# Moving four of six modulation segments from the first stage into the projection, and loading the first expert tiles one stage earlier

### Which function is being tuned?

```python
mod = c_act @ w_ada[l] + b_ada[l]                     # c_act = silu(c), one row of 1024
shift1, scale1, gate1, shift2, scale2, gate2 = jnp.split(mod[:, None, :], 6, axis=-1)
h = rms_norm(x, norm_pre_mix[l]) * (1.0 + scale1) + shift1      # x: 1024 x 1024
proj = h @ w_in[l]                                    # lru 1024, z 2048, xbc 3072, dt 32, gates 2048
...
y_lru = rg_lru(causal_depthwise_conv(lru_x, ...), ...)
y_ssd = ssd_mixer(ssd_xbc, ssd_z, ssd_dt, ...)
merged = sigmoid(gate_lru) * (y_lru @ w_lru_out[l]) + sigmoid(gate_ssd) * (y_ssd @ w_ssd_out[l])
x = x + gate1 * rms_norm(merged @ w_o[l], norm_post_mix[l])
h = rms_norm(x, norm_pre_ffn[l]) * (1.0 + scale2) + shift2
y_ffn = peer_ffn(h, peer_wq[l], peer_sub_keys[l], peer_down[l], peer_up[l])   # 8 heads, 16 of 16384 experts each
x = x + gate2 * rms_norm(y_ffn, norm_post_ffn[l])
```

### What was edited?

The first stage makes the two segments of the first norm only (four pieces), reads c as a broadcast operand, takes the norm in pairs of row blocks, and leaves the low parts of `hT` to GpSimd. The dt weights, their split and the first two projection tiles are loaded in it. The other eight pieces are loaded into one buffer during the xbc tiles, summed over the eight row blocks on VectorE, and added over the partitions by one product with ones, some tiles later. The last head's choice of keys for block 0 moves from the queries stage to the down stage, whose first two tiles are loaded at the end of the queries stage; the up stage cuts two tiles ahead of its first fetch of rows. (`B_XBC` is 8, `B_Z` is 32.)

```diff
+ADA_EARLY, ADA_LATE = (0, 1), (3, 4, 2, 5)
...
-        h_full = m.sb(st, "h_full", [P, 2, TH])
+        h_full = m.sb(st, "h_full", [P, 4, TH])
...
+        PIECES = ((0, 0), (1, 0), (0, 1), (1, 1))
...
+                for t in range(TB // 2):
+                    load_x(t)
+                for n in range(len(PIECES)):
                     piece(n)
-                    for t in (2 * n, 2 * n + 1):
-                        sp.dma_start(x_in[:, t, :], inp["x"][0, t * P:(t + 1) * P, :]).then_inc(x_loaded[t // 2], 16)
-                for g, (seg, norm) in enumerate(((2, "norm_post_mix"), (5, "norm_post_ffn"))):
+                for t in range(TB // 2, TB):
+                    load_x(t)
+                sp.dma_start(dt_raw[:], inp["w_in"][0, :, COL_DT:COL_DT + SH].rearrange("(k p) n -> p k n", p=P)
+                             ).then_inc(dt_loaded, 16)
+                for i in range(2):
+                    sp.dma_start(keep["w_raw"][:, i], inp["w_in"][0, :, COL_LRU + i * P:COL_LRU + (i + 1) * P]
+                                 .rearrange("(k p) n -> p k n", p=P)).then_inc(keep["w_in_loaded"][i], 16)
+                sp.dma_start(keep["dt_bias"][:], inp["ssd_dt_bias"][0].partition_broadcast(P)).then_inc(late_loaded, 16)
+                for g, seg in enumerate((2, 5)):
                     sp.dma_start(gate_rows[:, g, :], inp["b_ada"][0, seg * D:(seg + 1) * D].partition_broadcast(P)
-                                 ).then_inc(row_vecs_loaded, 16)
-                    sp.dma_start(norm_rows[:, g, :], inp[norm][0].partition_broadcast(P)).then_inc(row_vecs_loaded, 16)
-                for n in range(FIRST, MOD_PIECES):
-                    piece(n)
+                                 ).then_inc(late_loaded, 16)
+                sp.wait_ge(late_loaded, 48)
...
+                for n in range(TURNS):
+                    half, k = divmod(n, KD)
+                    sl = slice(half * TH, (half + 1) * TH)
+                    pool.wait_ge(hi_ready, n + 1)
+                    pool.tensor_tensor(hT[1][:, k, sl], h_full[:, n % 4, :], hT[0][:, k, sl].bitcast(F32), ALU.subtract
+                                       ).then_inc(lo_ready, 1)
+                pool.wait_ge(dt_loaded, 16)
+                pool.tensor_copy(dt_hi[:], dt_raw[:]).then_inc(dt_hi_done, 1)
+                pool.wait_ge(dt_hi_done, 1)
+                pool.tensor_tensor(dt_lo[:], dt_raw[:], dt_hi[:].bitcast(F32), ALU.subtract).then_inc(dt_lo_done, 1)
...
+                squares(0)
+                squares(1)
+                for n in range(4):
+                    high(n)
+                squares(2)
+                for n in range(4, KD):
+                    high(n)
+                squares(3)
+                for n in range(KD, TURNS):
+                    high(n)
...
-                dve.wait_ge(mod_step, 16)
-                nw = VEC["norm_pre_ffn"]
-                dve.scalar_tensor_tensor(mod[:, 3, :], mod[:, 3, :], 1.0, cols[:, nw:nw + KD],
-                                         ALU.add, ALU.mult).then_inc(mult_ready, 1)
-
-                dve.wait_ge(piece_out, MOD_PIECES)
-                dve.tensor_tensor(gate_rows[:], gate_rows[:], norm_rows[:], ALU.mult).then_inc(rows_ready, 1)
+                for n in range(4):
+                    full(n)
+                scale(2)
+                for n in range(4, KD):
+                    full(n)
+                scale(3)
+                for n in range(KD, TURNS):
+                    full(n)
...
-                    pe.wait_ge(ada_loaded[n % 4], 16 * (n // 4 + 1))
-                    if n >= 4:
-                        pe.wait_ge(piece_out, n - 3)
+                    pe.wait_ge(ada_loaded[n], 16)
                     for k in range(KD):
-                        mm = pe.matmul(ps_r[n % 4][:], c_wide[:, k, :], w_ada[:, n % 4, k, :],
-                                       start=(k == 0), stop=(k == KD - 1))
+                        mm = pe.matmul(ps_r[n][:], c_cols[:, k:k + 1].to_broadcast([P, P]), w_ada[:, n, k, :], start=(k == 0), stop=(k == KD - 1))
                     mm.then_inc(piece_done, 1)
...
+        with ExitStack() as early:
+            ada = m.sb(early, "w_ada_late", [P, KD, TH])
+            norm_rows = m.sb(early, "norm_rows", [P, 2, D])
+            diag = m.sb(early, "mod_diag_late", [P, 4, P])
+            ada_sum = m.sb(early, "ada_sum", [P, TH])
...
                     def body(i, u):
+                        if isinstance(i, int) and i < 2:
+                            return
                         wait_from(sp, lo_done, i - 1)
                         sp.dma_start(w_raw[:, u], w_in(col, i)).then_inc(w_loaded[u], 16)
...
+                def load_ada(n):
+                    i, half = divmod(n, 2)
+                    at = ADA_LATE[i] * D + half * TH
+                    if n:
+                        sp.wait_ge(ada_step, n * KD)
+                    sp.dma_start(ada[:], inp["w_ada"][0, :, at:at + TH].rearrange("(k p) n -> p k n", p=P)
+                                 ).then_inc(ada_loaded, 16)
+
+                for g, name in enumerate(("norm_post_mix", "norm_post_ffn")):
+                    sp.dma_start(norm_rows[:, g, :], inp[name][0].partition_broadcast(P)).then_inc(norm_loaded, 16)
+                for i in range(B_XBC, B_Z):
+                    load(SEGMENTS[1][2])(i, i % 2)
+                    if (i - B_XBC) % 3 == 0:
+                        load_ada((i - B_XBC) // 3)
+                for lo, hi, col in SEGMENTS[2:]:
                     pairs(sp, lo, hi, load(col))
...
-                pairs(pool, B_XBC, B_Z, cut)
-                pool.wait_ge(small_loaded, 96)
+
+                for i in range(B_XBC, B_Z):
+                    cut(i, i % 2)
+                pool.wait_ge(small_loaded, 64)
+                pool.wait_ge(late_done, 2)
                 quads(pool, cut, lru)
...
-                pairs(pe, B_XBC, B_Z, tile)
+
+                def spread_ada(n):
+
+                    pe.wait_ge(ada_step, (n + 1) * KD)
+                    if n == 0:
+                        pe.wait_ge(acs_act, 2)
+                    if n >= 2:
+                        pe.wait_ge(ada_out, n - 1)
+                    pe.matmul(ps_g[:, n % 2, :], ones_, ada_sum[:], start=True, stop=True).then_inc(ada_mm, 1)
+
+                for i in range(B_XBC, B_Z):
+                    if i > B_XBC + 1 and (i - B_XBC) % 3 == 1:
+                        spread_ada((i - B_XBC) // 3 - 1)
+                    tile(i, i % 2)
+                spread_ada(2 * len(ADA_LATE) - 1)
+                pe.wait_ge(ada_out, 2 * len(ADA_LATE))
...
-                pairs(act, B_XBC, B_Z, lambda i, u: conv(i, u, 1))
+                for i in range(B_XBC, B_Z):
+                    conv(i, i % 2, 1)
+                act.wait_ge(late_done, 2)
...
-                conv(B_XBC, 0, 1)
-                conv(B_XBC + 1, 1, 1)
-                pairs(dve, B_XBC + 2, B_Z, lambda i, u: conv(i, u, 1))
+
+                def take_ada(n):
+
+                    i, half = divmod(n, 2)
+                    out = ps_g[:, n % 2, :]
+                    dve.wait_ge(ada_mm, n + 1)
+                    if i < 2:
+                        blocks = slice(half * 4, half * 4 + 4)
+                        if n:
+                            dve.wait_ge(mod_step, 2 * n)
+                        dve.tensor_tensor(diag[:], out.rearrange("p (a b) -> p a b", b=P),
+                                          ident[:].unsqueeze(1).to_broadcast([P, 4, P]), ALU.mult).then_inc(ada_out, 1)
+                        dve.wait_ge(ada_out, n + 1)
+                        dve.reduce_sum(mod[:, 2 + i, blocks], diag[:], axis=AX.X).then_inc(mod_step, 1)
+                        dve.wait_ge(mod_step, 2 * n + 1)
+                        at = ADA_LATE[i] * KD + half * 4
+                        dve.tensor_tensor(mod[:, 2 + i, blocks], mod[:, 2 + i, blocks], cols[:, at:at + 4], ALU.add
+                                          ).then_inc(mod_step, 1)
+                    else:
+                        part = gate_rows[:, i - 2, half * TH:(half + 1) * TH]
+                        dve.tensor_tensor(part, out, part, ALU.add).then_inc(ada_out, 1)
+
+                def add_ada(n, k):
+
+                    if k == 0:
+                        dve.wait_ge(ada_loaded, 16 * (n + 1))
+                    if n and k == 0:
+                        dve.wait_ge(ada_mm, n)
+                    if k == 0:
+                        dve.tensor_scalar(ada_sum[:], ada[:, k, :], c_cols[:, k:k + 1], None, ALU.mult).then_inc(ada_step, 1)
+                    else:
+                        dve.wait_ge(ada_step, n * KD + k)
+                        dve.scalar_tensor_tensor(ada_sum[:], ada[:, k, :], c_cols[:, k:k + 1], ada_sum[:], ALU.mult, ALU.add
+                                                  ).then_inc(ada_step, 1)
+
+                for i in range(B_XBC, B_Z):
+                    conv(i, i % 2, 1)
+                    n, third = divmod(i - B_XBC, 3)
+                    if n and third == 1:
```

(178 more changed lines are left out.)

13 lines of the change are left out of this document (removed).

### What did one profiled run look like?

The page is one execution under the profiler, slowest core; times in us unless marked ns, Lnnn a source line. Parts: engine busy times, 40 slices in busy tenths (PEclk is TensorE's granted clock), DMA queues, the critical chain, the costliest instruction groups (busy, mean ns, idle before and its releaser), DMA issues. The chain is left out here.

```text
span 4139.5 us, 58970 instructions
## 1 busy us (share of the span) xinstructions
PE 3899.4 (94%) x21728; PEld 3215.5 (78%) x21728; DVE 2544.7 (61%) x4787; ACT 1692.7 (41%) x3248; POOL 1793.9 (43%) x1275
## 2 busy tenths in 40 slices
PE   8899999989899969898999999999969999999998
PEld 4688888856677769888999899999947767777666
DVE  3455411148775326688999899987765555555555
ACT  2123343368422431126777777777512222222222
POOL 0333333359445112133333333345466666666664
PEclk9999999999999989999999999999989999999999
DMA  7222323358566332177888888899999989999997
GB/s 306 53 83 96 99 94 102 106 179 273 165 193 187 102 121 62 46 262 233 267 266 277 257 276 269 275 295 360 360 334 330 329 319 343 330 332 329 325 327 281
DMA packets 639576, 956.53 MB, mean 231 GB/s; under 512 B 198996, under 2 KB 416740, under 8 KB 638436
## 3 DMA queue, kind: packets, MB, share of 16 engines
q1 hardware_dynamic: 319492, 423.09, 31.2%
q0 software_dynamic: 110592, 402.70, 27.7%
q10 hardware_dynamic: 209248, 127.55, 9.9%
HBM read 807.33 MB, written 145.88 MB: 230 GB/s over the span
## 5 line engine op out<-in xcount | busy, mean ns | idle before, releaser
L1909 POOL DMA_INDIRECT down_rows<-in_peer_down_dram,row_ids x384 | 457.0, 1190 | 850.9 <-DVE row_u L2049 761.9
L1930 PE MATMUL p_u<-h2T_hi,downT_hi 128*128 128x320 f32 x2048 | 656.8, 321 | 11.4 <-ACT gelu_out L1980 11.4
L1930 PE MATMUL p_u<-h2T_lo,downT_hi 128*128 128x320 f32 x2048 | 636.8, 311 | 0.0
L1930 PE MATMUL p_u<-h2T_hi,downT_lo 128*128 128x320 f32 x2048 | 636.2, 311 | 0.0
L2049 DVE CUSTOM_DVE_ANT_0 gate_rows<-down_rows,x_tok_rows 128x1024 f32<-128x1024 f32 x384 | 469.2, 1222 | 86.1 <-DMA down_rows<-in_peer_down_dram,row_ids 69.2
L2205 POOL DMA_INDIRECT up_rows<-in_peer_up_dram,row_ids_turned x384 | 417.2, 1086 | 240.8 <-PE p_rows L2368 145.8
L2407 PE MATMUL p_y<-up_hi,coef_hi 128*128 128x512 f32 x1240 | 494.8, 399 | 1.1 <-DVE coef_lo L2302 1.1
L2407 PE MATMUL p_y<-up_lo,coef_hi 128*128 128x512 f32 x1240 | 485.5, 392 | 0.0
L2407 PE MATMUL p_y<-up_hi,coef_lo 128*128 128x512 f32 x1240 | 482.7, 389 | 0.0
L2312 DVE TENSOR_TENSOR y_acc<-p_y,y_acc 128x512 f32<-128x512 f32 x310 | 211.3, 690 | 372.9 <-PE p_y L2407 338.4
L517 PE MATMUL p<-hT_hi,w_hi 128*128 128x512 f32 x1024 | 405.1, 396 | 0.0
(11 more groups left out here) (351 smaller groups left out, 7918.6 us busy)
## 6 DMA issues: line engine op xcount, KB each, us to landing
down_raw<-in_peer_down_dram SPq DMA_DIRECT2D x128, 512.0 KB
up_raw<-in_peer_up_dram SPq DMA_DIRECT2D x128, 512.0 KB
scratch_gu<-gelu_out ACTq DMA_DIRECT2D x128, 320.0 KB
gelu_in<-scratch_gu SPq DMA_DIRECT2D x128, 320.0 KB
weights_in<-scratch_w SPq DMA_DIRECT2D x128, 320.0 KB
w_raw<-in_w_in_dram SPq DMA_DIRECT2D x64, 512.0 KB
w_ada_sb<-in_w_ada_dram SPq DMA_DIRECT2D x12, 2048.0 KB, 14.6
scratch_w<-weights_out ACTq DMA_DIRECT2D x40, 512.0 KB
```

The source lines that it names most:

```text
L1909: pool.indirect_dma_start(out=rows[:, c % RING, :], out_offset=None, in_=inp["peer_down"][0], in_offset=bass.IndirectOffsetOnAxis(ap=row_i ...
L1930: mm = pe.matmul(ps_u[half][:, 0:HD], d[:, n % 3, k, :], h2[h][:, k, half * HD:(half + 1) * HD], start=(j == 0), stop=(j == 3 * KD - 1))
```

### How long did it take before?

| what | before |
|---|---|
| median of 3 executions | 4142.94 us |
| profiled execution, its own time | 4141.22 us |
| its span | 4139.5 us |
| mean granted TensorE clock | 0.977 of full speed |
| busy: PE, DVE, ACT, POOL | 94%, 61%, 41%, 43% of the span |
| 20 to 60 us: PE busy, granted clock, DMA | 35.26 of 40 us, 0.91, 410 GB/s |
| 100 to 140 us: PE busy, granted clock | 28.86 of 40 us, 0.87 |
| 300 to 400 us (xbc tiles): PE, DVE, POOL busy, clock | 100.00, 52.14, 30.98 of 100 us, 1.00 |

### Faster or slower?

The kernel now needs 1.5% more time.

| what | before | after |
|---|---|---|
| median | 4142.65 us (4 executions, one more than above) | 4207.03 us (4 executions, 4205.87 to 4215.18) |
| ratio after to before | | 1.0154, 95% interval 1.0141 to 1.0167 |
| span of the profiled execution | 4139.5 us | 4205.7 us |
| mean granted TensorE clock | 0.977 | 0.965 |

A forecast was written before the change was run, and what follows sets the result against it. The prediction took TensorE to set the pace in the first stage and the projection; removed time of -78 us and added time of +122 us gave net +44 us, 4187 us, with a range of 4135 to 4225.

The forecast's parts named there:

- the stall: Projection, xbc tiles: TensorE stalls about 13 us, seven times, as 24 us are needed where a tile has 10.9; +91 us.
- four terms: Xbc tiles: convolution end 8.4 us after the product, three additions 2.1, load and tile 9.4, cut 3.5; together 24 us.
- The convolution: Xbc tiles: it ends 8.4 us after the product before it; with three additions of some 0.7 us, 10.5 us.
- the wait ahead of the z tiles: Projection, before the z tiles: GpSimd waits for the last sum; about +19 us.
- restarts at the lower clock: TensorE, after idling, restarts at a lower granted clock (0.87 in the table); estimated at 12 us lost.
- the gain of the first stage: First stage: eight of twelve modulation pieces leave, so the projection's first product starts near 70 us, not 122.5; -53 us.
- the gain of the later stages: Early down tiles and one choice of keys less save 16 us of an 18.8 us wait; reordered cuts save 9.
- the predicted 9 us: Up stage: the reordered cuts take most of the 12.0 us wait; -9 us.
- The prediction's way to the other side: Xbc tiles: faster loads and additions fitting between convolutions halve the stall; +60 against -80 gives 4120 us; faster given 0.14.

### Why was the prediction right, and which terms were off?

**The main cause.** The slowdown comes from the late modulation loads standing in SyncE's order ahead of weight tiles that TensorE needs next. There is one buffer for the late pieces, so a load waits until VectorE has made the last addition of the piece before; SyncE issues in order, so the next weight tile waits too. With the same loads issued two weight tiles later, and nothing else changed, the kernel took 4130.07 us in place of 4207.03: 77 us, more than the whole slowdown of 64 us. (The two were timed apart, and the kernel before took 4.9 us more beside the second; by the ratios to it, 0.9963 and 1.0154, the gain is 79 us.) With the late pieces left out it took 4096.73 us, and the projection took 754.5 us, about as before the change (755.6), against 869.1 with the change as made.

**Right: the stall; its size a little too high.** The prediction put 24 us from one tile's last product to the next but one tile's first, less 10.9 us for the tile between: 13 us, seven times, +91. Between the tiles TensorE now waits 71.0 us in all for the cut (78.1 us less the 7.1 us ahead of the z tiles) and runs seven sums over the partitions of 1.0 us: 78 us, 11.2 us each. Three of four terms held: at the first stall, load and tile took 9.3 us (220.64 to 229.98; 9.4 predicted), the cut 3.45 us (3.5 predicted), three additions 2.3 us (2.1 predicted). The convolution was mis-sized. Its end, 8.4 us after the product, was read from a tile of the steady run, where ScalarE was busy at first and GpSimd's cut ran beside the convolution's first step:

```profile
357.95 1.02 ACT L567 COPY conv_in<-p 128x1024 f32<-128x1024 f32 x1 [0.70 <-ACT act_out L571]
...
359.16 2.23 DVE L674 TENSOR_SCALAR conv_out<-conv_in,cols 128x1024 f32<-128x1024 f32 x1 [4.36 <-ACT conv_in L567]
```

In the stall GpSimd has nothing to cut, and the same step is short:

```profile
213.59 0.81 DVE L719 TENSOR_SCALAR conv_out<-conv_in,cols 128x1024 f32<-128x1024 f32 x1 [0.60 <-ACT conv_in L610]
```

Convolution and additions together ended 8.1 us after the evacuation began (212.47 to 220.61), where 10.5 were predicted.

**Right: the wait ahead of the z tiles.** Predicted 19 us; measured 8.2 us for the last additions, 2.1 us for the sum and 7.1 us for gate rows and cut, 17.4 us.

**Near: restarts at the lower clock.** 12 us were put down, about 17.5 measured. After the first stall the first product takes 0.59 us to the next start, six more take 0.43 us each (the end of that run is shown below), and then the starts lie 0.23 us apart. The granted clock is 0.50 from 234.1 to 236.5 us and 1.00 from 237 to 241 us: 1.2 of 2.4 GHz after a wait of 9.31 us, and then the full clock. The stretch of the xbc tiles from 179.7 to 490 us has a mean of 0.88 (1.00 before).

```profile
236.22 0.63 PE L545 MATMUL p<-hT_hi,w_hi 128*128 128x512 f32 x1
236.64 0.46 PE L545 MATMUL p<-hT_lo,w_hi 128*128 128x512 f32 x1
236.94 0.39 PE L545 MATMUL p<-hT_hi,w_lo 128*128 128x512 f32 x1
237.17 0.40 PE L545 MATMUL p<-hT_hi,w_hi 128*128 128x512 f32 x1
```

Six intervals of 0.43 in place of 0.23 and a first one of 0.59 make about 1.6 us here. Over the eight waits 6 to 13 products follow the first at that pace, 73 in all: 73 times 0.20 and eight times 0.36, about 17.5 us. The Trainium skill, in "TensorE: Matmul & The Clock Gate", section "HAM oscillation — how this bites in real kernels", describes this shape: products that wait for each next load start each time at the lowered clock. The trace agrees, with eight such restarts.

**Left out, at no cost in the stalls: the sums over partitions.** Seven of the eight sums stand right behind a tile's last product and ahead of the wait, which ends with the next tile's cut whether a sum ran before it or not. The waits between tiles with their sums (78 us), the z tiles (17.4) and the restarts (17.5) name 113 of the 113.5 us.

**Too high: the gain of the first stage.** Predicted -53, measured -45.7 us (first dt product at 76.8 in place of 122.5 us). The forecast of a start near 70 us named 31 us of loads, 7 for the last piece and 20 for the low halves, 58 in all, and left the other 12 without a source. In the trace the last piece's products end at 44.2 us, the last low half at 74.3, and the split of the dt weights and the barrier bring the first product to 76.8. The step that failed is that the chain after the last piece was only GpSimd's sixteen low halves, about 20 us: they take 19.8 us of work, but squares and scaling of the second half of x are interleaved with the first half's, so TensorE waited 12.0 us for scaled rows at 61.75 us with eight low halves still to come, and GpSimd stood idle 6.9 us between them. That the start missed by 7 us only is luck, as the 12 us without a source cover most of what these terms lack.

**Too high: the gain of the later stages.** Of the down stage's wait of 18.8 us, 6.0 remain, a barrier; the queries stage, up to the first down product, became shorter by 10.2 us where 16 were predicted. In the up stage the predicted 9 us did not arrive: its wait for the cut fell from 12.0 to 1.2 us, but waits for coefficients and evacuations, 15.5 us against 2.6 us before, stand in its place, and the stage took 1113.3 us in place of 1109.8. The same up stage took 1109.1 us with the loads moved two tiles later, 1108.8 with loads of one eighth and 1116.8 with the late pieces left out, so no change of its length is shown.

**Sum.** Predicted -78 and +122, net +44; measured -56 (45.7 and 10.2) and +113.5, with 8.6 us spread over the other stages: +66.2 us on the span. The gains fell short by 22 us and the losses by 8.5, so with those 8.6 us the time lies 20 us above the forecast. The mechanism was right; that the losses came out so near is partly luck, as stalls put 13 us too high stand against restarts put 5 us too low. The prediction's way to the other side, stalls half as long and 4120 us, does not follow from its own terms: half of 91 with 19 and 12 makes +76, not +60, and with -78 about 4141 us.

### What carries over to other kernels?

Put work that is taken off a stage's critical path into the issuing order of the next stage only where its wait is over by the time it stands first, since one load that waits for a slow engine holds up every load behind it. Count such a wait from the event that ends it to the first use of the next load in that queue, and compare with the time the prefetch leaves; here moving the load by two places gave back 77 us. The late work is not free even then: the projection took 790.5 us with the loads moved and 754.5 without any late pieces, which uses up most of the 45.7 us that the first stage gained, and the kernel came out 0.4% faster than before the change. Size an operation from a row where its neighbours run, or don't run, as they will after the change.

### What did the runs show of the hardware?

The last three of the convolution's four steps, of 1024 columns each, took 3.93 us where GpSimd stood idle (kernel after, at 214.44 us) and 6.54 us beside GpSimd's cut (with each late load cut to one eighth, at 226.77 us); the cut itself went from 1.04 and 2.34 us to 1.83 and 3.20 us there. The Trainium skill, in "GPSIMD Engine Reference", section "Specifications", says that GpSimd shares its interfaces to SBUF with VectorE, with contention where a VectorE instruction has two SBUF inputs; these three steps have two, besides a column of scalars, and the trace agrees: both engines slow down. The first step has one such input and was slowed as well, from 0.81 us (213.59, kernel after) to 2.23 us beside the cut (359.16, kernel before). This is part of why a load that let the tile land 4.3 us earlier shortened the stalls by only 3.1 us on average: the cut behind it took 1.65 us longer at the first of them.
